# Triangles and inverses in a free weight buffer, modulation rows spread by SyncE, heads normalised between delta steps

**Trace summary.** How to read it: one execution, slowest core, us unless ns; L and a number is a source line. 1 busy time by engine, 2 the same in 40 slices (tenths; PEclk the granted TensorE clock), 3 DMA queues, 4 the chain that set the end, 5 groups by cost and what they waited for, 6 DMA issues and landing times. The chain is left out here.

```text
span 1919.2 us, 22747 instructions
## 1 busy us (share of the span) xinstructions
PE 1659.0 (86%) x9110; PEld 1158.4 (60%) x9110; DVE 539.8 (28%) x1235; ACT 393.8 (21%) x714; POOL 203.6 (11%) x351
## 2 busy tenths in 40 slices
PE   5799894887969699999997699999978599999994
PEld 2344442565546277888885345566657477888883
DVE  2277647722321400000000414445662200000002
ACT  2422211322220311111111411112212111111113
POOL 5000025000000100000001012223430000000000
PEclk9899997998989899999999799999999799999997
DMA  9981252184651488888882810060020688888842
GB/s 291 408 337 47 77 187 83 49 268 157 239 201 60 187 334 325 325 319 321 324 320 77 306 44 1 1 239 24 6 83 1 240 326 326 323 318 323 326 180 77
DMA packets 118703, 387.57 MB, mean 202 GB/s; under 512 B 27720, under 2 KB 27848, under 8 KB 110448
## 3 DMA queue, kind: packets, MB, share of 16 engines
q1 hardware_dynamic: 100304, 354.70, 49.5%
q10 hardware_dynamic: 14288, 19.40, 3.0%
q0 software_dynamic: 4048, 12.64, 2.0%
HBM read 332.51 MB, written 54.03 MB: 201 GB/s over the span
## 5 line engine op out<-in xcount | busy, mean ns | idle before, releaser
L2393 PEld LDWEIGHTS bank<-work,ring 128*128 128x128 f32 x4096 | 465.7, 193 | 17.9 <-issue 17.9
L2393 PE MATMUL bank<-work,ring 128*128 128x128 f32 x4096 | 466.2, 276 | 2.7 <-ACT work L1215 2.7
L2404 PE MATMUL bank<-ring,work 128*128 128x512 f32 x512 | 228.1, 598 | 19.6 <-DVE work L1745 19.6
L1745 DVE TENSOR_TENSOR work<-work,bank 128x512 f32<-128x512 f32 x32 | 22.0, 688 | 731.5 <-ACT work L1225 731.5
L2404 PEld LDWEIGHTS bank<-ring,work 128*128 128x128 f32 x512 | 94.6, 190 | 134.2 <-issue 134.2
L2236 PE MATMUL bank<-uT,ring 128*128 128x512 f32 (+1 forms) x384 | 148.6, 524 | 0.0
L1960 PE MATMUL bank<-uT,ring 128*128 128x512 f32 x320 | 139.0, 593 | 0.0
L1927 PE MATMUL bank<-ring,csil 128*2 128x256 f32 x768 | 91.2, 388 | 22.7 <-ACT rstd L924 12.9
L1960 PEld LDWEIGHTS bank<-uT,ring 128*128 128x128 f32 x320 | 60.3, 190 | 74.5 <-issue 74.5
L1225 ACT ACTIVATE work<-bank 128x512 f32<-128x512 f32 x32 | 19.1, 598 | 394.7 <-PE bank L2393 394.7
L2266 PEld LDWEIGHTS bank<-work 128*128 128x128 f32 x512 | 70.6, 202 | 45.5 <-DVE work L1802 21.3
(11 more groups left out here) (344 smaller groups left out, 1626.0 us busy)
## 6 DMA issues: line engine op xcount, KB each, us to landing
ring<-in_w SPq DMA_DIRECT2D x96, 2048.0 KB, 11.1
ring<-in_w_mod SPq DMA_DIRECT2D x24, 2048.0 KB, 10.1
ring<-in_c_w_in SPq DMA_DIRECT2D x10, 2048.0 KB, 11.3
work<-pass_in SPq DMA_DIRECT2D x34, 512.0 KB, 10.9
ring<-in_ab_w_in SPq DMA_DIRECT2D x8, 2048.0 KB, 16.8
pass_out<-work ACTq DMA_DIRECT2D x32, 512.0 KB, 8.5
pass_in<-level SPq DMA_DIRECT2D x24, 512.0 KB, 14.3
pass_out<-level SPq DMA_DIRECT2D x24, 512.0 KB, 13.3
```

The lines of the kernel that those rows point to most:

```text
L1745: dve.tensor_tensor(act_e[:, :, :], silu_e[:, :, :], bank[3][:, :].rearrange("p (k e) -> p k e", e=P), ALU.mult).then_inc(gated, 1)
L2393: mm = pe.matmul(bank[b][:, P * f:P * f + P], w[:, k, P * f:P * f + P], he[:, half_, k, :], start=(k == 0), stop=(k == J - 1))
L2404: mm = pe.matmul(bank[4 + b][:, :], act_e[:, f, :], w[:, f, 512 * b:512 * b + 512], start=(f == 0), stop=(f == FT - 1))
```

**Timings so far.**

| What | Value |
| --- | --- |
| median of 3 runs (lowest to highest) | 1918.84 us (1917.42 to 1920.91) |
| profiled execution: its own time, its span | 1921.19 us, 1919.2 us |
| busy over the span: PE, DVE, ACT, POOL | 1659.0, 539.8, 393.8, 203.6 us |
| PE busy, 250 to 300 and 300 to 350 us | 43.77 and 28.86 us |
| granted clock in these two stretches | 0.99 and 0.77 of full speed |
| VectorE's part of the inversion, first to last instruction | 275.11 to 313.04 us |
| last projection tile on PE ends | 292.17 us |
| last modulation row of the delta steps on PE ends | 539.33 us |
| scaling and update of the first output tile on DVE (L1641) | 567.58 us |

**Reference program.**

```python
p = u @ w_in                                 # q,k,v,o of group A; q,k,v,z of group B; gates
# group A, both directions: mLSTM, chunk by chunk
y_a = head_rms_norm(h_a, norm_a) * sigmoid(oa)
# group B, both directions: gated delta rule
a_strict = where(strict, (kb @ kc.T) * decay, 0)
tmat = eye + a_strict                        # its inverse is applied to v and k
att  = (qc @ kc.T) * decay
v_new = u_ - w_ @ s                          # step over the chunks
o     = qd_ @ s + att @ v_new
s     = gl_ * s + kd_.T @ v_new
y_b = head_rms_norm(o_b, norm_b) * silu(zb)
x  += gate * (concat(y_a, y_b) @ w_out)      # gate, shift, scale: rows of silu(c) @ w_mod
```

**Modification.**

- The 32x32 blocks and their inverses (`low32`, `inv32`) move from `work` to the second half of ring buffer 5; the products of the inversion (`outer32`) go to `work`.
- Each of the four delta heads has its own buffer for its decay row (`decay_b`), all loaded ahead; the blocks of a head are gathered as soon as the head's triangle is stored. ScalarE's exponentials of the decays, and two of the key products on PE, come one to two tiles earlier. The gate tiles are projected before the value tiles.
- The first mLSTM head no longer waits for the store of the inverses.
- Modulation rows have two staging rows instead of one, and for the sixteen rows of the delta steps SyncE issues the spreads, each behind the load of the weights four slots on.
- Heads 0 to 5 are normalised, turned and taken back during steps 0 to 3 of the second pair; heads 6 and 7 at the end. The output product begins with three tiles over heads 0 to 5.

```diff
+OUT_BANKS = ([6, 7, 4, 5], [4, 5, 6, 7])
-IN_GROUPS = ([0, 5, 4, 6, 1, 2, 3, 7], ...
+IN_GROUPS = ([0, 5, 4, 6, 1, 3, 2, 7], ...
...
-        modrow = rstd[0:34, 0:256]
+        modrows = [rstd[0:34, 256 * b:256 * b + 256] for b in range(2)]
...
-        low32 = area(10272, BLOCK, BLOCK)
-        inv32 = area(11296, BLOCK, BLOCK)
-        outer32 = ring[5][:, 2048:2560].rearrange("p (d n) -> p d n", d=2)
+        decay_b = [bc[:, 0, 0:1024], bc[:, 1, 0:1024], area(4096, 1024), area(5120, 1024)]
+        low32 = ring[5][:, 2048:3072].rearrange("p (r f) -> p r f", r=BLOCK)
+        inv32 = ring[5][:, 3072:4096].rearrange("p (r f) -> p r f", r=BLOCK)
+        outer32 = area(8224, 2, 256)
...
 # SyncE
+            def load_low32(h):
+                sp.wait_ge(lower_stored[h % 2], 16 * (h // 2 + 1))
+                if h == 0:
+                    sp.wait_ge(silu_done, 12)
+                for d in range(2):
+                    for i in range(P // BLOCK):
...
+            def spread(q):
+                sp.wait_ge(row_copied, 1 + q + 1)
+                for g in range(2):
+                    for w in range(2):
+                        sp.dma_start(modvs[...], modrows[q % 2][...]).then_inc(mod_spread[q % 2], 16)
...
-            load_decay(0)
-            load_decay(1)
+            for h in range(H_A):
+                load_decay(h)
...
                 store_lower(h)
-                if h < 2:
-                    load_decay(h + 2)
-            load_low32()
+                if h:
+                    load_low32(h - 1)
+            load_low32(H_A - 1)
...
-            for n in mod_at[8:MOD_LAST] + [out_at, out_at + 1] + mod_at[MOD_LAST:MOD_LAST + 2]:
-                load(n)
+            for q in range(MOD_QK, MOD_LAST):
+                load(mod_at[q] + 4)
+                spread(q)
...
 # ScalarE
+            def modulation_row(q, row):
+                b = 6 + q % 2
                 act.wait_ge(mod_summed, q + 1)
-                    act.wait_ge(mod_spread, 64 * q)
+                    act.wait_ge(mod_spread[q % 2], 64 * (q // 2))
...
                     if h == 0:
                         act.wait_ge(lower_stored[0], 32)
                         act.wait_ge(lower_stored[1], 32)
-                        act.wait_ge(inv32_stored, 16)
...
                     for s in range(C):
                         q = MOD_QK + 8 * p + 2 * s
-                        if s:
-                            modulation(q - 1, q)
+                        if s or p:
+                            modulation_row(q - 1, modrows[1])
+                        for h in range(2 * s - 2, 2 * s) if p and s else ():
+                            take_feats(0, h, 6 + h % 2, gain_h, T)
                         delta_step(p, s)
-                        modulation(q, q + 1)
-                    modulation(q + 1, q + 2)
+                        modulation_row(q, modrows[0])
+                modulation_row(MOD_LAST - 1, modrows[1])
+                root_heads(1, 6, 8)
+                for h in (6, 7):
+                    take_feats(0, h, h - 6, gain_h, T)
...
 # VectorE, delta
                         delta_step(p, s)
+                        if p and s < 3:
+                            if s == 0:
+                                invert_roots(0, 0, 6)
+                            for h in (2 * s, 2 * s + 1):
+                                scale_head(0, h, C)
...
 # TensorE
-                if t in (15, 16, 19, 20):
-                    key_products((15, 16, 19, 20).index(t))
+                if t in (15, 16, 18, 19):
+                    key_products((15, 16, 18, 19).index(t))
...
                 if s:
+                    if p:
+                        pe.wait_ge(feats_ready, 2 * s - 1)
                     fill(3)
+                    if p:
+                        pe.wait_ge(row_copied, 1 + MOD_QK + 8 + 2 * s)
+                        turn_feats(0, 2 * s - 1, 7, C)
+                        pe.wait_ge(feats_ready, 2 * s)
...
                 fill(2 if s else 4)
+                if p and s < 3:
+                    pe.wait_ge(row_copied, 1 + MOD_QK + 8 + 2 * s + 1)
+                    turn_feats(0, 2 * s, 6, C)
...
             delta()
-            finish_heads(0, 8, C)
-            mix_out(0, T, 0)
+            slot_arrived(pe, slot_at["out", 0, 0, 0])
+            slot_arrived(pe, slot_at["out", 0, 1, 0])
+            pe.wait_ge(feats_ready, 6)
+            for j in range(3):
+                if j < 2:
+                    pe.wait_ge(row_copied, 1 + MOD_LAST - 1 + j)
+                out_heads(0, j, 0, 6, T, 0)
+            for h in (6, 7):
+                turn_feats(0, h, h - 6, C)
+            pe.wait_ge(feats_ready, 8)
+            for j in range(3):
+                out_heads(0, j, 6, 8, T, 0)
+            pe.wait_ge(o_step, o_after(1, C - 1, 3))
+            mix_out(0, 3, T, 0)
```

More of the change, by code:

```diff
@@ L258, in hybrid_block @@
         work_set = sem("work_set")
+        decay_loaded = sem("decay_loaded")
         bc_loaded = [sem(f"bc_loaded{i}") for i in range(2)]
@@ L339, in hybrid_block @@
         row_copied = sem("row_copied")
-        mod_spread = sem("mod_spread")
+        mod_spread = [sem(f"mod_spread{i}") for i in range(2)]
         tile_summed = sem("tile_summed")
@@ L522, in store_lower @@
                 sp.wait_ge(att_ready, 2 * h + 2)
-                sp.dma_start(att_dram[h], bc[:, h % 2, 0:1024].rearrange("p (d c t) -> p d c t", d=2, c=C)).then_inc(
-                    att_stored[h % 2], 16)
+                sp.dma_start(att_dram[h], streams(decay_b[h])).then_inc(att_stored[h % 2], 16)
             def load_decay(h):
[L528 to L536, removed]
+                sp.dma_start(decay_b[h], row_dram[1, h:h + 1, 0:1024].broadcast_to([P, 1024])).then_inc(decay_loaded, 16)
+            def load_low32(h):
+                sp.wait_ge(lower_stored[h % 2], 16 * (h // 2 + 1))
+                if h == 0:
+                    sp.wait_ge(silu_done, 12)
                 for d in range(2):
@@ L539, in load_low32 @@
                         o = slice(BLOCK * i, BLOCK * i + BLOCK)
[L540 to L543, removed]
+                        at = 64 * d + 16 * i + 4 * h
+                        sp.dma_start(low32[at:at + 4, :, :], lower_dram[h, o, d, :, o].rearrange("r c f -> c r f")).then_inc(
+                            low32_loaded, 16)
+            def spread(q):
+                sp.wait_ge(row_copied, 1 + q + 1)
+                for g in range(2):
+                    for w in range(2):
+                        sp.dma_start(modvs[64 * (q % 2) + 32 * g:64 * (q % 2) + 32 * g + 32, q // 2:q // 2 + 1, w, :],
+                                     modrows[q % 2][32 * g + w:32 * g + w + 1, :].rearrange("w (p v j) -> w p v j", j=J, v=1)).then_inc(
+                                         mod_spread[q % 2], 16)
             def load_inv(p):
@@ L579, in _ @@
             filler = level[:, :, :, :].rearrange("p d l t -> p (d l t)")[:, 0:D]
-            sp.wait_ge(consts_ready, 1)
+            sp.wait_ge(consts_ready, 2)
             for rows in (pass_in, pass_out):
@@ L759, in _ @@
                 pool.tensor_tensor(sq[:, j % 4, :], t, t, ALU.mult).then_inc(qk_squared, 1)
-            pool.wait_ge(qk_step, 16)
+            pool.wait_ge(v_turned, 4)
             pool.memset(inv32[:, :, :], 0.0).then_inc(inv32_set, 1)
@@ L764, in _ @@
             pool.memset(inv32[:, :, :].rearrange("p r f -> p (r f)")[:, 0:BLOCK * BLOCK:BLOCK + 1], 1.0).then_inc(inv32_set, 1)
+            pool.wait_ge(att_stored[0], 32)
+            pool.wait_ge(att_stored[1], 32)
+            pool.memset(va[:, :, :, P:P + 1], 1.0).then_inc(work_set, 1)
             pool.wait_ge(low32_loaded, 16 * 32)
             pool.wait_ge(inv32_set, 2)
+            pool.wait_ge(work_set, 2)
             for k in range(BLOCK - 1):
@@ L914, in norm @@
                 modulate(n, t0)
-            def modulation_row(q, b, v, o, row=modrow):
+            def modulation_row(q, row):
+                b = 6 + q % 2
                 act.wait_ge(mod_summed, q + 1)
-                if not isinstance(q, int) or q >= MOD_QK:
-                    act.wait_ge(mod_spread, 64 * q)
+                if q >= MOD_QK:
+                    act.wait_ge(mod_spread[q % 2], 64 * (q // 2))
                 for g in range(2):
@@ L925, in modulation_row, with spread @@
                 ins.then_inc(row_copied, 1)
+            def spread(q, row):
                 act.wait_ge(row_copied, 1 + q + 1)
@@ L928, in modulation_row @@
                     for w in range(2):
[L929 to L934, removed]
+                        act.dma_start(modvs[64 * (q % 2) + 32 * g:64 * (q % 2) + 32 * g + 32, q // 2:q // 2 + 1, w, :],
+                                      row[32 * g + w:32 * g + w + 1, :].rearrange("w (p v j) -> w p v j", j=J, v=1)).then_inc(
+                                          mod_spread[q % 2], 16)
             def take(n, dst, func=ACT.Copy, scale=1.0):
@@ L1027, in _ @@
             for q in range(MOD_QK):
```

(148 more changed lines are left out.)

41 lines of the change are left out of this document (15 added, 26 removed).

**Effect.** The edit saved 3.2% of the run time.

The changed kernel takes 1860.82 us (median of four runs, 1859.47 to 1868.36), the kernel before 1919.55 us beside it (1917.42 to 1920.91): a ratio of 0.9682, 95% interval 0.966 to 0.9704, or 58.7 us less. The profiled execution is the longest of the four, 1868.36 us with a span of 1866.2 us.

What follows compares the result with a forecast made beforehand. TensorE was taken to bound the kernel; -24 us (first mLSTM head), -8 us (delta steps) and -18 us (after the last row) sum to -50 us, shaded a little to 1870 us, range 1857 to 1889 us.

Steps and rivals of the forecast that it cites:

- The inversion: Before the first mLSTM head: VectorE's inversion ends before the last tile, TensorE's 23.3 us wait falls to 1 or 2: -24 us.
- an 18.1 us wait: VectorE's wait in the inversion for gathered blocks; gathering head by head was to remove most of it.
- The delta steps: ScalarE's 69.2 us behind spreads of rows holds up TensorE; SyncE spreading and two staging rows, less turning heads: -8 us.
- 8 of the 10.7 us ahead of the second pair's levels: TensorE's wait before the second pair's levels: some 8 of 10.7 us go with SyncE spreading and two staging rows.
- 9 of the 11.7 us at the rows: TensorE's waits at the rows of the delta steps: some 9 of 11.7 us go with the new spreading.
- turning six heads: Cost in the delta steps: about 0.6 us a head, with three waits for ScalarE: +9 us together.
- the three waits for ScalarE to take a head back: In the delta steps, TensorE waits three times, 1 to 2 us each; part of the +9 us.
- The end of layer 0's mixer: After the last row: 36 of the product's 128 instructions (15.6 us) run first, 2 to 3 us turning and waiting left: -18 us.
- The way to the other side: Spreads behind 2 MB loads land late, rows hold TensorE 8 us in eight steps, 64 us: 1933 us; slower 0.03.

**Why the prediction was nearly right, and where steps of it missed.**

The time was forecast at 1870 us in a range of 1857 to 1889; 1860.8 us was measured. The main cause of the 58.7 us is that TensorE no longer stands behind two chains of other engines: the triangular inversion (24.6 us) and ScalarE's spreading of modulation rows (about 33 us). The first is shown by putting it back. The second is a difference of two traces, of the kernel before and of one with the new spreading and all heads normalised at the end as before; no run took out both halves of the new spreading at once. The normalisation between the steps, the most visible part of the change, is worth about 1 us in the traces and nothing that the timing shows.

**The inversion, forecast -24 us: right in size and cause, with one step missed.** The prediction put VectorE's inversion at about 246 to 284 us, ahead of the last projection tile. It ran from 253 to 291 us against a last tile at 294: the waits for decay rows went, but gathering the blocks head by head was to remove most of an 18.1 us wait, and 10.8 us of it remained. That cost nothing, as it still ended nearly 3 us ahead of the tile. The stretch from the first mLSTM scores fell from 87.3 to 62.7 us. With the removed waits on the store of the inverses put back, that stretch stayed at 62.7 us (kernel time 1865.3 us, ratio to the kernel before 0.9702 against 0.9682, intervals overlapping); with the inversion late again and no such wait, it took 79.8 us (kernel time 1881.5 us). The profile before named ScalarE, waiting for the store, as what held TensorE for 23.3 us; that row was only the last link of the chain. Without it, late VectorE held TensorE for 14.7 us at the next product.

**The delta steps, forecast -8 us: this step missed; it was -15.6 us** (-3.9 in the first pair of heads, -12.6 ahead of the second pair's steps, +0.9 in these). The prediction let spreads by SyncE with two staging rows return 8 of the 10.7 us ahead of the second pair's levels and 9 of the 11.7 us at the rows, and took off 9 us for turning six heads. The last sum is just what was measured, 55.1 us with the turns and 46.1 us without, but its parts are not: the three waits for ScalarE to take a head back were 0.8 us each and not 1 to 2, and two waits of 1.6 us for VectorE's scaling, which the prediction did not have, made up for it. The terms that were too small are those of the spreading: 12.6 us came back where 8 were forecast, and 12.0 where 9 were. The levels returned 12.6 us, as the whole wait went and the matmuls behind it were at the full granted clock: that stretch had 0.83 of full speed before and 1.00 after. The second pair's steps without turns fell by 8.1 us (54.2 to 46.1), and the first pair by another 3.9. Within that, a cost was overlooked: the second staging row took the place of the steps' gains, which moved to a tile that the mLSTM heads use. ScalarE must now wait for the last mLSTM head before it issues the load of the gains, and does so ahead of its copies for the levels. TensorE waits 3.8 us there (0.7 before), and in the changed kernel the clock was granted at 0.74 over the first 19.4 us of the pair.

Both halves of the new spreading are needed. With ScalarE issuing the DMAs again and two staging rows, the second pair's steps took 62.3 us (kernel time 1870.7 us): the four issues of a row, some 2.5 us, delay its next copy. With SyncE issuing and one staging row they took 63.9 us and the levels ahead of them 3.5 us more (1874.0 us): ScalarE waited 58.4 us for spreads, over both pairs. The changed kernel's 55.1 us has neither. The Trainium skill says, on the page "DMA: Bandwidth & Descriptors", section "Issuing engines are not separate DMA queues", that starting DMAs from several engines only saves the sequencer's time to initiate them, which is usually small beside the transfer. The first half agrees with this case: SyncE's spreads, seen with one staging row, landed no sooner than ScalarE's had, some 8 us behind the copy, and what ScalarE saved was its own time. As to the second, the issue of the four DMAs of 1 KB took 2.5 of these 8 us, and on the engine that TensorE waits for it counted: 7.2 us of one pair's steps.

**The end of layer 0's mixer, from the last row to the end of the output product, forecast -18 us: the size was right (-18.8 us), the reason only in part.** The prediction gave all of it to the product that starts with six heads. With all eight heads normalised behind the steps, as before, the end still shrank by 8.5 us, since ScalarE reaches its square root 3.3 us behind the last row and not 12.1. The normalisation between the steps shrinks it by another 10.2 us, and the steps pay 9.0 us for that. Its net worth is 1.2 us in the traces; the timing doesn't tell it from nothing (1861.95 us without it, ratio 0.9655 against 0.9682, which leans the other way by 5 us, with overlapping intervals). The early start of the product belongs to it and is worth 7.2 us within it: with the heads normalised between the steps but the product started late, the end took 64.5 us (1871.3 us). The new spreading and the early start are two cures for one wait: with ScalarE spreading again, the early start still hid the delay at the end, which stayed at 57.3 us.

**The way to the other side** (1933 us) was that spreads queued behind 2 MB loads would come too late. The queue order is as feared, but with two rows a spread has two rows' time to land, and TensorE's waits show no row copy in the changed kernel's delta steps. With one staging row 9 to 13 us were lost, but not to the queue: the spreads landed about as long after the copy as when ScalarE issued them. Why a spread of 4 KB takes some 8 us in either queue was not tried.

**Little was lost later**, where the forecast had nothing: the routing and the rest took 4.1 us more in the profiled execution, of which 2.3 us are a longer wait for the first expert's tokens (12.5 us against 10.2). The seven traces with the change all have 1251.0 to 1254.1 us behind that point and the one trace of before has 1248.5; what that is was not tried.

**What to carry to other kernels.**

Before a wait is credited to the engine that the profile names, follow the chain behind it: an in-order engine that waits, then issues small DMAs, then copies, delays everything behind it in its list, here also a square root far from the DMAs. When a change carries several cures, time each without the others; a part that removes a long wait may be worth little once another part has shortened the same wait, and the work it moves into a busier stretch costs in full. Where a busy engine hands over through one staging buffer, try the issue on another engine and a second buffer together: here either alone left 7 or 12 us of the cost. And look at what the second buffer displaces.

**What the runs showed of the hardware.**

The granted clock after the same short idle differed between executions. After an idle of 3.8 us ahead of the first pair's levels the sixteen matmuls took 2.45 to 3.79 us in six of the seven traces with the change, and 2.05 us in one. Ahead of the first pair's levels TensorE stood 3.81 us in the changed kernel and 3.82 us with the spreads by ScalarE; the same sixteen matmuls behind it (changed kernel first) took

```profile
364.18 3.78 PE L2170 MATMUL bank<-uT,work 128*128 128x128 f32 x16 [3.81 <-ACT uT L1146]
```

```profile
364.89 2.05 PE L2172 MATMUL bank<-uT,work 128*128 128x128 f32 x16 [3.82 <-ACT uT L1145]
```

The longer is at the lower of the clock's two levels, 1.2 GHz (granted clock 0.50 of full speed), the shorter at 2.4 GHz (1.00). Over the first pair that is 71.1 against 67.1 us; the other five traces have 70.2 to 71.4. A difference of 4 us between two kernels in one trace each may be the clock's, and is no verdict on their edits.
